# Scores of high and low keys in one 256-column matmul, summed by VectorE

## The edit

The keys' high and low parts move into one tensor, so that one matmul with 256 moving columns gives both products of a chunk, side by side, into twice the PSUM: a tile's first four chunks go to `sc[g]`, its last four to `pv`, which both tiles of a pair use. VectorE adds the two products into SBUF, into `prob` for even tiles and into the space of two mix tiles for odd ones (into `brope` for the last tile). The mask, the maximum and the exponential then work in SBUF. New waits on `b_sum` guard `pv`. The odd tile's scores stand one projection unit later in TensorE's order, and in the loop VectorE normalises the even tile before it takes up the odd tile's scores.

```diff
--- before.py
+++ after.py
@@ -134,8 +134,9 @@
 
 
         bk_at = next_address()
-        bk = [sb("bk0", [P, HD + HALF], F32R), sb("bk1", [P, HD + HALF], F32R)]
-        bkl = [sb("bkl0", [P, HD + HALF], F32R), sb("bkl1", [P, HD + HALF], F32R)]
+
+        b_keys = [sb("b_keys0", [P, 2, HD + HALF], F32R), sb("b_keys1", [P, 2, HD + HALF], F32R)]
+        bk, bkl = ([k[:, n, :] for k in b_keys] for n in range(2))
         v_tail = sb("v_tail", [P, CHUNK])
 
         bq_at = next_address()
@@ -200,6 +201,8 @@
         fold_mid = nc.alloc_sbuf_tensor_at("fold_mid", [P, HALF], F32, offset=x_at + 4 * HALF * (3 * KT + MIX_B + 5))
         fold_end = nc.alloc_sbuf_tensor_at("fold_end", [P, HALF], F32, offset=bq_at)
 
+        odd_scores = nc.alloc_sbuf_tensor_at("odd_scores", [P, 2, HALF], F32, offset=x_at + 4 * HALF * (2 * KT + MIX_B + 4))
+
         bv = nc.alloc_sbuf_tensor_at("bv", [P, CHUNKS, 2, P], F32R, offset=res_at)
 
         stats = av[:, 0:QT * 4 * 6].rearrange("p (t c s) -> p t c s", t=QT, c=4)
@@ -232,8 +235,11 @@
 
         b_sc = [v[:, :].rearrange("p (u c k) -> p u c k", u=2, c=4) for v in sc]
 
+        b_parts = [[v[:, :].rearrange("p (c l k) -> p c l k", c=4, l=2) for v in (sc[g], pv)] for g in range(2)]
+
         b_out = [[pv, sc[0]], [pv, sc[1]]]
         b_prob = prob[:, :, :].rearrange("p s c -> p (s c)")[:, 0:CHUNKS * P].rearrange("p (u c k) -> p u c k", u=2, c=4)
+        odd_prob = odd_scores[:, :, :].rearrange("p u (c k) -> p u c k", c=4)
         last_prob = brope[:, :, :].rearrange("p u (c k) -> p u c k", c=4)
         b_pt = pt[:, :, :, :, :].rearrange("p b h l q -> p (b h l q)")[:, 0:CHUNKS * 2 * P] \
             .rearrange("p (u c l k) -> p u c l k", u=2, c=4, l=2)
@@ -288,6 +294,7 @@
         c_low_ok = sem("c_low_ok")
         c_fold = sem("c_fold")
         bs_full = sem("bs_full")
+        b_sum = sem("b_sum")
         bs_max = sem("bs_max")
         bs_exp = sem("bs_exp")
         bs_prob = sem("bs_prob")
@@ -362,9 +369,9 @@
                 return av[:, 0:HALF]
             return (fold_end if isinstance(v, int) and v >= B_TILES - 2 else fold_mid)[:]
 
-        def probs(v):
-
-            return last_prob if isinstance(v, int) and v == B_TILES - 1 else b_prob
+        def probs(v, g):
+
+            return last_prob if isinstance(v, int) and v == B_TILES - 1 else (b_prob, odd_prob)[g]
 
         block = ctx.enter_context(nc.Block())
 
@@ -619,14 +626,14 @@
                 pe.wait_ge(bq_ok, v - g + ((B_TILES + 1) * it + 3))
 
                 pe.wait_ge(bt_lo, v * 2 + (2 * B_TILES * it + 2))
-                pe.wait_ge(b_fold, v * 2 + (2 * B_TILES * it + 1))
+                pe.wait_ge(b_fold, v * 2 + (2 * B_TILES * it + 2 - g))
                 for c in range(CHUNKS):
+                    if c == 4 and g:
+                        pe.wait_ge(b_sum, v * 2 + 2 * B_TILES * it)
                     unseen = CHUNK if half(it) == 0 and c == 0 else 0
-                    o = sc[g][:, P * c + unseen:P * (c + 1)]
                     q = bq[g][:, c, :, :].rearrange("p h q -> p (h q)")
                     ks = slice(CHUNK * c + unseen, CHUNK * c + P)
-                    mm(o, q, bk[g][:, ks], True, False)
-                    last = mm(o, q, bkl[g][:, ks], False, True)
+                    last = mm(b_parts[g][c // 4][:, c % 4, :, unseen:P], q, b_keys[g][:, :, ks], True, True)
                     if c % 4 == 3:
                         last.then_inc(bs_full, 1)
 
@@ -635,13 +642,15 @@
                 for u in range(2):
                     pe.wait_ge(bs_prob, v * 2 + (2 * B_TILES * it + u + 1))
                     for c in range(4):
-                        last = nc.tensor.transpose(b_sc[g][:, u, c, :], probs(v)[:, u, c, :], ident[:])
+                        last = nc.tensor.transpose(b_sc[g][:, u, c, :], probs(v, g)[:, u, c, :], ident[:])
                     last.then_inc(bt_full, 1)
 
             def b_attend(it, v, g):
 
                 pe.wait_ge(prod_ok, MIXES * it + 2 * C_PAIRS + 2)
                 pe.wait_ge(b_fold, v * 2 + (2 * B_TILES * it + 2))
+                if g == 0:
+                    pe.wait_ge(b_sum, v * 2 + (2 * B_TILES * it + 4))
                 for u in range(2):
 
                     pe.wait_ge(bt_lo, v * 2 + (2 * B_TILES * it + u + 1 + 4))
@@ -740,8 +749,8 @@
                     quarter(1)
                     b_scores(it, t * 2, 0)
                     quarter(2)
+                    quarter(3)
                     b_scores(it, t * 2 + 1, 1)
-                    quarter(3)
                     pe.wait_ge(rope_raw, t * 2 + (ROTS * it + 3))
                     pe.wait_ge(gate_ok, t * 2 + (MIXES * it + 2 * C_PAIRS + 1))
                     quarter(4)
@@ -763,12 +772,13 @@
                     quarter(14)
                     quarter(15)
                 b_scores(it, B_TILES - 2, 0)
-                b_scores(it, B_TILES - 1, 1)
 
                 def gate_unit(s):
                     project(it, O0 - U_B + s, s % 4, acc[s // 4][:, :], s % RING)
                 pe.wait_ge(gate_ok, MIXES * it + 2 * C_PAIRS + B_TILES - 2)
-                for s in range(4):
+                gate_unit(0)
+                b_scores(it, B_TILES - 1, 1)
+                for s in range(1, 4):
                     gate_unit(s)
                 b_transpose(it, B_TILES - 2, 0)
                 pe.wait_ge(gate_ok, MIXES * it + 2 * C_PAIRS + B_TILES - 1)
@@ -956,14 +966,10 @@
             def b_exp(it, v, g, u):
                 n = 2 * g + u
                 act.wait_ge(bs_max, v * 2 + (2 * B_TILES * it + u + 1))
-                if not (isinstance(v, int) and v == B_TILES - 1):
-
-                    act.wait_ge(bt_full, v * 2 + 2 * B_TILES * it)
-                else:
-                    act.wait_ge(rope_ok, (B_TILES + 1) * (it + 1))
                 nc.scalar.activation(esink[:, n, :], nmax[:, n, :], ACT.Exp, bias=sink1[:, g, 0:1])
                 for c in range(4):
-                    last = nc.scalar.activation(probs(v)[:, u, c, :], b_sc[g][:, u, c, :], ACT.Exp, bias=nmax[:, n, c:c + 1],
+                    last = nc.scalar.activation(probs(v, g)[:, u, c, :], probs(v, g)[:, u, c, :], ACT.Exp,
+                                                bias=nmax[:, n, c:c + 1],
                                                 accum_out=psums[:, n, c:c + 1])
                 last.then_inc(bs_exp, 1)
 
@@ -1338,13 +1344,20 @@
                 return last
 
             def b_max(it, v, g):
+                if isinstance(v, int) and v == B_TILES - 1:
+                    dv.wait_ge(rope_ok, (B_TILES + 1) * (it + 1))
+                else:
+                    dv.wait_ge(bt_full, v * 2 + (2 * B_TILES * it - 2 * g))
                 for u in range(2):
                     n = 2 * g + u
                     dv.wait_ge(bs_full, v * 2 + (2 * B_TILES * it + u + 1))
+                    V.tensor_reduce(probs(v, g)[:, u, :, :], b_parts[g][u].rearrange("p c l k -> p c k l"), AX, ALU.add
+                                    ).then_inc(b_sum, 1)
+                    dv.wait_ge(b_sum, v * 2 + (2 * B_TILES * it + u + 1))
                     if half(it) == 0 and u == 0:
 
-                        V_(V.memset(b_sc[g][:, 0, 0, 0:CHUNK], NEG_INF))
-                    V_(V.tensor_reduce(mx[:, n, :], b_sc[g][:, u, :, :], AX, ALU.max, negate=True))
+                        V_(V.memset(probs(v, g)[:, 0, 0, 0:CHUNK], NEG_INF))
+                    V_(V.tensor_reduce(mx[:, n, :], probs(v, g)[:, u, :, :], AX, ALU.max, negate=True))
                     V.tensor_scalar(nmax[:, n, :], mx[:, n, :], sink1[:, g, 1:2], None, ALU.min).then_inc(bs_max, 1)
 
             def b_normalise(it, v, g):
@@ -1354,7 +1367,7 @@
                     V_(V.tensor_tensor(mx[:, n, :], psums[:, n, :], esink[:, n, :], ALU.add))
                     V_(V.reciprocal(rinv[:, n, :], mx[:, n, :]))
                     r = rinv[:, n, :].rearrange("p (c o) -> p c o", o=1).to_broadcast([P, 4, P])
-                    V.tensor_tensor(probs(v)[:, u, :, :], probs(v)[:, u, :, :], r, ALU.mult).then_inc(bs_prob, 1)
+                    V.tensor_tensor(probs(v, g)[:, u, :, :], probs(v, g)[:, u, :, :], r, ALU.mult).then_inc(bs_prob, 1)
 
             def b_lo(it, v, g):
                 for u in range(2):
@@ -1564,8 +1577,8 @@
                     b_max(it, i, 0)
                     if pending:
                         mix_lo_of(i - 1)
+                    b_normalise(it, i, 0)
                     b_max(it, i + 1, 1)
-                    b_normalise(it, i, 0)
                     rotate(i + (ROTS * it + 4))
                     rotated_query(i + (QS * it + C_PAIRS + 4), 0)
                     b_lo(it, i, 0)
```

## The program it belongs to

```python
def swa_sink_attention(q, k, v, sinks):
    ...                                   # rotary on 16 of 64 dims, 16 heads, 2 key heads
    s = jnp.einsum('bnqhgd,bnkhd->bnhgqk', qc, kb).astype(jnp.float32) * (B_HEAD_DIM ** -0.5)
    s = jnp.where(valid[None, :, None, None, None, :], s, NEG_INF)
    sink = jnp.broadcast_to(...)
    p = jax.nn.softmax(jnp.concatenate([s, sink], axis=-1), axis=-1)[..., :-1]
    o = jnp.einsum('bnhgqk,bnkhd->bnqhgd', p.astype(vb.dtype), vb)

def hybrid_layer(x, ...):
    h = jnp.einsum('bsd,de->bse', x, w_in)
    ...
    mix = jnp.concatenate([a_out, b_out, c_out], axis=-1)
    y = jnp.einsum('bse,ed->bsd', mix, w_out)
    return _layer_norm(DEEPNORM_ALPHA * x + y, ln_gain, ln_bias)
```

## Baseline

| | |
|---|---|
| median of 3 runs | 2915.96 us |
| profiled execution, its own time | 2914.47 us |
| its span | 2912.7 us |
| PE busy | 2874.2 us (99%), 13776 matmuls |
| DVE busy | 1601.1 us (55%) |
| ACT busy | 1278.2 us (44%) |
| POOL busy | 1261.3 us (43%) |
| granted TensorE clock | 0.999 of full speed |
| chain that ended last | PE 92%, DVE 4%, issue 3%, ACT 1% |

### One profiled run, no edit

How to read it: one execution, slowest core, us unless ns; L and a number is a source line. 1 busy time by engine, 2 the same in 40 slices (tenths; PEclk the granted TensorE clock), 3 DMA queues, 4 the chain that set the end, 5 groups by cost and what they waited for, 6 DMA issues and landing times.

```text
span 2912.7 us, 46171 instructions
## 1 busy us (share of the span) xinstructions
PE 2874.2 (99%) x13776; PEld 2396.6 (82%) x13776; DVE 1601.1 (55%) x2834; ACT 1278.2 (44%) x2683; POOL 1261.3 (43%) x926
## 2 busy tenths in 40 slices
PE   8999999999999999999999999999999999999998
PEld 6888888888888888888888888888888888888886
DVE  5555666522666666651156666664126666666424
ACT  4444455422444445542244444553224444455421
POOL 4444444444444434444444444444444444444441
PEclk9999999999999999999999999999999999999999
DMA  6344332454444422345454443224544444233442
GB/s 194 124 120 123 84 87 83 130 177 154 127 144 141 140 83 77 90 120 155 149 167 145 149 144 90 79 83 139 165 155 136 130 141 140 80 85 85 127 148 109
DMA packets 189148, 364.14 MB, mean 125 GB/s; under 512 B 18912, under 2 KB 27136, under 8 KB 185344
## 3 DMA queue, kind: packets, MB, share of 16 engines
q1 hardware_dynamic: 185264, 347.25, 39.0%
q10 hardware_dynamic: 3792, 15.73, 1.4%
HBM read 320.94 MB, written 45.11 MB: 126 GB/s over the span
## 4 chain that ended last, share of the span: by engine, by line
PE 92%; DVE 4%; issue 3%; ACT 1%; POOL 0%; ACTq 0%; DVEq 0%; POOLq 0%
PE acc L540 63%; PE sc L540 17%; PE pv L540 8%; PE sc L600 2%; PE sc L638 1%; DVE prob L1357 0%; DVE nmax L1348 0%; DVE mx L1347 0%; PE sc L564 0%; ACT mixl L873 0%; DVE nmax L1316 0%; DVE sc L1314 0%; DVE brope L1357 0%; PE pv L564 0%; PE acc L570 0%
## 5 line engine op out<-in xcount | busy, mean ns | idle before, releaser
L1226 POOL TENSOR_TENSOR wl<-raw,wh 128x512 fp32r<-128x512 f32 x920 | 1260.6, 1375 | 1607.8 <-ACT wh L873 1583.8
L540 PE MATMUL acc<-xh,wh 128*128 128x512 f32 x2624 | 1036.2, 395 | 12.6 <-DVE xl L1258 8.6
L540 PE MATMUL acc<-xh,wl 128*128 128x512 f32 x2624 | 1023.8, 390 | 0.0
L540 PE MATMUL acc<-xl,wh 128*128 128x512 f32 x2624 | 1023.6, 390 | 0.0
L873 ACT ACTIVATE wh<-raw 128x512 fp32r<-128x512 f32 x920 | 571.5, 630 | 982.5 <-PE acc L540 674.5
L540 PEld LDWEIGHTS acc<-xh,wh 128*128 128x128 f32 x2624 | 493.6, 188 | 114.6 <-issue 14.0
L540 PEld LDWEIGHTS acc<-xh,wl 128*128 128x128 f32 x2624 | 493.0, 188 | 105.4
L540 PEld LDWEIGHTS acc<-xl,wh 128*128 128x128 f32 x2624 | 494.0, 188 | 95.0
L540 PE MATMUL sc<-wh,mixh 128*128 128x512 f32 x496 | 193.4, 390 | 0.1
L540 PE MATMUL sc<-wh,mixl 128*128 128x512 f32 x496 | 193.1, 389 | 0.0
L540 PE MATMUL sc<-wl,mixh 128*128 128x512 f32 x496 | 192.9, 389 | 0.0
(11 more groups left out here) (201 smaller groups left out, 3641.5 us busy)
## 6 DMA issues: line engine op xcount, KB each, us to landing
raw<-in_wall SPq DMA_DIRECT2D x920, 256.0 KB, 2.7
res_scratch<-res ACTq DMA_DIRECT2D x12, 1024.0 KB, 4.7
res<-res_scratch SPq DMA_DIRECT2D x12, 1024.0 KB, 4.9
res<-in_x SPq DMA_DIRECT2D x8, 1024.0 KB, 5.5
x_scratch<-res SPq DMA_DIRECT2D x8, 1024.0 KB, 4.7
prob<-x_scratch SPq DMA_DIRECT2D x32, 256.0 KB, 3.4
res<-x_scratch SPq DMA_DIRECT2D x8, 1024.0 KB, 5.4
hist_scratch<-mixh SPq DMA_DIRECT2D x8, 768.0 KB, 4.4
```

Of the source, the lines that this page charges most:

```text
L540: return nc.tensor.matmul(o, lhsT, rhs, start=start, stop=stop)
L1226: nc.gpsimd.tensor_tensor(wl[:, s, :], raw[:, s, :], wh[:, s, :].bitcast(F32), ALU.subtract).then_inc(w_lo, 1)
```

## A guess before measuring

The prediction took TensorE, busy for 99% of the span, to bound the kernel. Its terms, -26 + 12 + 15 us, summed close to zero, giving 2916 us with a range from 2903 to 2929 us.

## On the chip

The edit cost 0.85% of the run time.

The changed kernel takes 2941.51 us (median of 4 runs, 2939.86 to 2942.42) against 2916.14 us for the kernel before, measured beside it: a ratio of 1.0085 with a 95% interval of 1.0073 to 1.0097. It is slower by 25 us. The profiled execution took 2942.18 us and its span is 2940.4 us.

A forecast was written before the change was run, and what follows sets the result against it.

The forecast's parts named there:

- TensorE gives up 0.8 us for each tile, 26 us in all.: In TensorE's score matmuls, eight of 256 columns replace sixteen: about 0.8 us less per tile, some 26 us over 32 tiles.
- A sum of 128x1024 takes 1.2 to 1.4 us.: On VectorE, each tile gets two added sums reading 128x1024 from PSUM, estimated at 1.2 to 1.4 us each.
- VectorE's chain in the loop is 1.5 to 2 us later, so TensorE waits for about 1 us in each turn, 12 us back.: In the loop, VectorE's later chain makes TensorE wait about 1 us in each of 12 turns: 12 us back.
- Behind the loop the odd tile's second half waits for 3.7 us for the shared buffer, 15 us in all.: After the loop, the odd tile's second half waits for the even tile's sum: about 3.7 us in four stages, 15 us.
- The sum of the three terms is zero.: Over the whole kernel, -26 + 12 + 15 comes close to zero; within 0.2% had chance 0.38.
- The strongest way to slower: small operations held up by GpSimd lengthen both chains, so that each turn waits for 2 us and each end of a stage for 5 us, 2934 us.: In loop and stage ends, GpSimd delays to VectorE cause 2 and 5 us waits: about 2934 us; slower had chance 0.30.

## Review

### Why the prediction was wrong

The forecast was 2916 us, no change, within 2903 to 2929 us. The kernel took 2941.51 us against 2916.14 us. The main cause is that the sums which replace TensorE's accumulation stand in VectorE's serial chain between a tile's scores and its probabilities: 64 sums of 1.22 us. With the sums cut to 8 of 128 keys from the second loop turn on, and everything else as in the change, the kernel took 2903.6 us, 38 us less than with whole sums and 13 us less than before the change.

- *TensorE gives up 0.8 us for each tile, 26 us in all.* Right. Eight matmuls of 256 columns took 0.94 us where sixteen of 128 columns had taken 1.73 us, and with the short sums a loop turn of two tiles was 1.7 us shorter than before (49.3 against 51.0 us).
- *A sum of 128x1024 takes 1.2 to 1.4 us.* Right: 1.22 us.
- *VectorE's chain in the loop is 1.5 to 2 us later, so TensorE waits for about 1 us in each turn, 12 us back.* The mechanism was right and this term was too small. The value matmuls in the loop waited for 21.2 us in all, where before the change they had not waited. In the second turn the chain was 3.4 us later, measured from the first scores to the end of the rotary work (17.4 against 14.0 us). Its four sums are 4.9 us. Of these, 1.7 us fell into time in which VectorE had stood idle before the change (0.93 and 0.81 us), and 0.4 us came back because VectorE starts sooner after the first scores. GpSimd added 0.6 us: it held up small operations of VectorE for 2.2 us in this turn, but had held up others for 1.6 us before the change. And each turn has two such meetings of chain and value matmuls, of which only the odd tile's was counted. That one came to 0.72 us in the second turn; the even tile's, which was left out, came to 1.79 us there and to 1.92 us in the third turn.
- *Behind the loop the odd tile's second half waits for 3.7 us for the shared buffer, 15 us in all.* Right in size (3.5 us, 13.8 us in all), too narrow in cause. With the odd scores moved behind two more projection units that wait vanished, but TensorE waited for 5.2 us before it could transpose the even tile's probabilities, and the kernel took 2949.9 us. The limit is VectorE's order, which takes up the even tile's scores 4.3 us after they begin (518.72 against 514.44 us), as it did before the change, and then needs about 9 us for both tiles' sums and maxima (to 527.6 us) before it normalises anything.
- *The sum of the three terms is zero.* This is the step that failed most, by a term that was not in it: the clock. In the kernel after, the granted clock fell to half in each stage once after one of the loop's long waits and once after the wait behind the loop, there for twice as long in the last stage. Each single stretch lost 1.6 to 1.7 us, about 15 us in all (1 minus the clock of each 10 us window, times its length); the kernel before had no such stretch inside its stages. With waits of 33 us (21.6 + 13.8, less the 2.3 us of before) and 15 us of clock against a saving of 26 us, 22 of the 25 us are accounted for. The rest is about what the value matmuls cost more once they have waited, by an estimate: the eight of a tile took 1.16 us after the wait of 1.79 us (435.37 to 436.53 us) and 0.95 us without a wait before the change (434.05 to 435.00 us), 0.2 us for each of 19 waits, 4 us. No run separated this.
- *The strongest way to slower: small operations held up by GpSimd lengthen both chains, so that each turn waits for 2 us and each end of a stage for 5 us, 2934 us.* The loop's waits came near this (21.2 us in 12 turns, 1.8 us each), but the sums made them and not GpSimd, the ends stayed at 3.5 us, and here too the clock was left out.

The change of order alone left the time as it was (2915.0 us), so the order is not the cause. The new scores in the loop alone gave 2928.0 us and behind the loop alone 2928.9 us: eight tiles cost as much as the other 24. In those two traces the waits behind the loop were followed by 10.2 us of lost clock and the loop's by 1.7 us, so part of this is the clock, which did not fall after every such wait. That TensorE has little other work behind the loop to put between scores and probabilities is the likely reason for the rest; it was not tested.

### What to carry to other kernels

Work that moves from a full engine to one that is half idle is free only if the receiving engine's chain has slack where it lands: measure the time between the step of that chain that an instruction waits for and that instruction (here 3.2 us for the even tile and 2.3 us for the odd one, before the change), and take off both what is added and what the faster engine comes earlier. Count every place in a turn where the two meet, and the end of the loop by itself, where there is no next turn to hide behind. To such a wait of TensorE add what the clock may take after it (here 1.7 us a time, after some waits and not after others), and where an early wait is moved away by reordering, look for the next wait on the same chain first.

### What the runs showed of the hardware

**A matmul of 256 columns costs hardly more than one of 128.** With 32-bit data in this kernel's float32r form the spacing of 128-column matmuls is 0.11 us (sixteen took 1.73 us before the change) and that of 256-column ones 0.118 us (four in 0.47 us, 414.26 to 414.73 us in the kernel after); 512 columns take 0.23 us.

**Half clock after a wait.** The timeline of PE in the kernel after, behind the value matmuls that had waited for 1.92 us until 488.01 us:

```profile
489.19 0.40 PE L547 MATMUL acc<-xh,wh 128*128 128x512 f32 x1
489.42 0.51 PE L547 MATMUL acc<-xl,wh 128*128 128x512 f32 x1
489.73 0.63 PE L547 MATMUL acc<-xh,wl 128*128 128x512 f32 x1
490.16 0.63 PE L547 MATMUL acc<-xh,wh 128*128 128x512 f32 x1
490.58 0.63 PE L547 MATMUL acc<-xl,wh 128*128 128x512 f32 x1
...
492.72 0.51 PE L547 MATMUL acc<-xh,wh 128*128 128x512 f32 x1
493.06 0.40 PE L547 MATMUL acc<-xl,wh 128*128 128x512 f32 x1
```

The spacing goes from 0.23 to 0.43 us, from 2.4 to 1.2 GHz, and back: eight matmuls that cost 1.6 us more. The clock column (the third from the right) shows the same in the later stages of the kernel after, in a window around a loop turn of the second stage and in one around the part behind the loop of the fourth:

```profile
1160.00:1190.00 30.00, 28.09 (x131) 23.21 (x130) 23.36 (x42) 15.67 (x43) 10.32 (x8) 0.94 0.23 61
...
2715.00:2745.00 30.00, 26.66 (x121) 22.15 (x120) 20.60 (x43) 16.82 (x53) 9.72 (x8) 0.89 0.25 68
```

A wait of this length does not bring the stretch every time. With the sums cut to 8 of the 128 keys the loop's long waits were gone and a wait of 2.0 us was left behind the loop in each stage; only the last of the four was followed by a stretch. The kernel with the change in the loop alone had the same waits of up to 1.9 us, and its trace shows a stretch after them in the first stage only. The kernel with only the order changed had one after a wait of 0.99 us, at 362 us, where the kernel before waited as long and kept its clock. And the traced execution of the kernel after has one more, of 1.7 us, after a wait of 2.57 us at its start (14.15 us), ahead of all the changed work. What decides it was not settled. The Trainium skill, "TensorE: Matmul & The Clock Gate", section "What's actually happening", says that the slow state is the default and activity releases it; that the drops inside the stages follow waits here, in kernels with the new matmuls and without them, agrees.

**Small VectorE operations beside GpSimd.** `mx<-psums,esink`, 128x4 elements, took 0.16 us in the first turn and 1.25 us twice in the second. GpSimd's work in the second turn, from the timeline of POOL:

```profile
413.57 3.87 POOL L1232 TENSOR_TENSOR wl<-raw,wh 128x512 fp32r<-128x512 f32 x3 [5.08 <-ACT wh L883]
419.94 1.49 POOL L1232 TENSOR_TENSOR wl<-raw,wh 128x512 fp32r<-128x512 f32 x1 [2.50 <-ACT wh L883]
422.19 1.35 POOL L1232 TENSOR_TENSOR wl<-raw,wh 128x512 fp32r<-128x512 f32 x1 [0.76 <-ACT wh L883]
```

Both slow operations end when GpSimd's does (421.44 against 421.43 us, 423.56 against 423.54 us). Before the change other operations of this turn were held up: a `nmax` of 128x4 elements took 1.14 us instead of 0.23 us, and the first rotary operation 1.40 us instead of 0.69 us, so such delays move with the schedule and are not simply added by a change. The reductions were not slowed: the sum at 415.03 us, which reads PSUM, and the maximum at 416.48 us, which reads SBUF, ran beside GpSimd's work of 413.57 to 417.44 us and took 1.22 and 0.69 us, as elsewhere; all 64 sums took between 1.210 and 1.226 us. The Trainium skill, "SBUF — State Buffer", section "Who interferes with whom", says that a VectorE instruction with two inputs in SBUF contends with a GpSimd instruction that reads SBUF, and that `tensor_reduce` on trn2 does not; both agree with these rows.
